# Sixteen modulation groups of a streaming encoder layer, moved from attention into the projections

## The edit

The sixteen groups are multiplied and added at the end of steps 1, 2, 3, 4 and 7 of chunks 1 and 2 (two, one, two, one, two groups), in bank 6, and at step 7 in bank 7. Their weights go into three buffers: two are columns 1536 to 2047 of the keys (eight rows of 512 bytes per partition each), one is the end of the values; the first three are loaded in steps 5 to 7 of chunk 0. The forget columns of chunks 2 and 3 and the head transposes of tiles 4 and 8 get a wait for the add of the group before them. The ones column of the values is set in two parts.

```diff
--- before.py
+++ after.py
@@ -144,6 +144,8 @@
     z = Zone(130560, 179968)
     kT = z((NH, S), BF16)
     Vaug = z((NT, NH, 65), BF16)
+    wa_late = [kT[:, :, 1536 + 256 * i:1792 + 256 * i] for i in range(2)]
+    wa_late.append(arena[:, 175808 // 4:179904 // 4].bitcast(BF16).rearrange("p (k c) -> p k c", k=8))
     z = Zone(130560, 179968)
     wa8 = [z((8, 256), BF16) for _ in range(8)]
     z.at = 130560
@@ -192,7 +194,6 @@
     z = Zone(ZB, 212736)
     kc_, vc_ = z((4, 512), BF16), z((4, 512), BF16)
     Pf, PTs = z((32, 16), F32), z((4, 4, 32), BF16)
-    wa1 = z((8, 256), BF16)
     sacc = z((4, 256), F32)
     clf, spost, Ecache = z((4, 8, NH), F32), z((4, 8, NH), F32), z((4, 8, NH), F32)
     en32, PTn = z((4, 4, 2, 16), F32), z((4, 4, 2, 16), BF16)
@@ -252,6 +253,12 @@
     W_ORDER = (0, 1, 2, 4, 3, 5, 6, 7)
 
 
+    LATE = {}
+    for j in (1, 2):
+        for s, gs in ((1, (0, 1)), (2, (2,)), (3, (3, 4)), (4, (5,)), (7, (6, 7))):
+            LATE[j, s] = [8 * j + g for g in gs]
+
+
 
     att, block_end = [], {}
     for j in range(4):
@@ -286,7 +293,6 @@
     LN_C = {conv_end(j, 3) + 7 + 2 * c: (j, c) for j in range(5) for c in range(4)}
     CAT = {block_end[j, 2 * a + 1] + 2: (j, a) for j in range(4) for a in range(4)}
     UNIT = {18 + 15 * w: w for w in range(8)}
-    MODS = {9 + 8 * g: 8 + g for g in range(16)}
     LAST = NB + 4
 
     def sum_bank(t):
@@ -355,6 +361,8 @@
                     store_kv(4 * j + c)
                 if t is not None and t <= 16:
                     load_x(t)
+            if j == 2:
+                e.wait_ge(*at("mod_mm", 22))
             if j < 3:
                 zero_rows(j + 1)
         e.wait_ge(*at("u", 3, 3))
@@ -464,7 +472,7 @@
         e.wait_ge(*at("mod", 7))
         e.wait_ge(*at("h_hi", 3))
         e.wait_ge(*at("h_lo", 3))
-        e.memset(Vaug[:, :, :, 64:65], 1.0).then_inc(*sig("v_one"))
+        e.memset(Vaug[:, 0:12, :, 64:65], 1.0).then_inc(*sig("v_one"))
 
         def head_gain(i):
 
@@ -496,14 +504,28 @@
             if i < 16:
                 if i == 0:
                     e.wait_ge(*at("v_one"))
+                if i == 12:
+                    e.wait_ge(*at("mod_mm", 23))
+                    e.memset(Vaug[:, 12:16, :, 64:65], 1.0).then_inc(*sig("v_one.late"))
+                    e.wait_ge(*at("v_one.late"))
                 e.tensor_copy(out=Vaug[:, i, :, 0:64], in_=vout.rearrange("p (h d) -> p h d", h=NH)).then_inc(
                     *sig("pool.V", i))
             else:
                 e.tensor_copy(out=Vnew[0:R], in_=vout[0:R]).then_inc(*sig("pool.V", i))
 
+        def load_wa(g):
+            if g >= 11:
+                e.wait_ge(*at("mod_mm", g - 3))
+            e.dma_start(out=wa_late[g % 3], in_=I["w_ada"][g]).then_inc(*sig(f"wa_late{g % 3}", g, by=16))
+
         for j in range(5):
             nxt = tiles_of[j + 1] if j < 4 else []
             for s in range(8):
+                if j == 0 and s >= 5:
+                    load_wa(3 + s)
+                for g in LATE.get((j, s - 1), LATE.get((j - 1, 7), []) if s == 0 else []):
+                    if g + 3 <= 23:
+                        load_wa(g + 3)
                 for c, t in enumerate(nxt):
                     if steps_of(j)[0][c] == s:
                         tree(t, sqx, "xsq", "")
@@ -518,11 +540,6 @@
                             in0=delta.unsqueeze(1).to_broadcast([128, 32, 32]),
                             in1=conv_wG[:, 32 * c:32 * c + 32].unsqueeze(2).to_broadcast([128, 32, 32]),
                             op=ALU.mult).then_inc(*sig("tap_w", c))
-
-        def load_wa(g):
-            if g > 8:
-                e.wait_ge(*at("mod_mm", g - 1))
-            e.dma_start(out=wa1, in_=I["w_ada"][g]).then_inc(*sig("wa_next", g, by=16))
 
         def load_cache(w):
             if w > 0:
@@ -539,7 +556,6 @@
         e.wait_ge(*at("h_hi", 16))
         e.wait_ge(*at("qk_t", 16))
         e.wait_ge(*at("u", 4, 3))
-        load_wa(8)
         load_cache(0)
         for n in range(LAST):
             for j, c in conv_done.get(n, []):
@@ -572,8 +588,6 @@
                     e.wait_ge(*at("s_pool.post", k + 1))
                     e.tensor_tensor(out=spost[:, :, k], in0=spost[:, :, k + 1], in1=clf[:, :, k + 1], op=ALU.add).then_inc(
                         *sig("s_pool.post", k))
-            if n in MODS and MODS[n] < 23:
-                load_wa(MODS[n] + 1)
             if n == conv_end(4, 3) + 1:
                 e.wait_ge(*at("cv", 4, 3))
                 for hh in range(2):
@@ -972,6 +986,11 @@
                         *sig("qn", i))
                     if s > 4:
                         heads_k(i - 1)
+                for g in LATE.get((j, s), []):
+                    mod_add(g, 7 if s == 7 else 6)
+                    if g == 19:
+                        e.wait_ge(*at("mod", 19))
+                        scale_rows(A2, 4, n2gT, "A2")
 
         def sample_heads():
 
@@ -1012,11 +1031,6 @@
                     e.wait_ge(*at("pool.V", 16))
                 e.tensor_scalar(out=yf[:, c, 0:n_], in0=bank(6)[:, 0:n_], scalar1=conv_bT[:, c:c + 1], scalar2=None,
                                 op0=ALU.add).then_inc(*sig("yf", j, c))
-            if n in MODS:
-                mod_add(MODS[n], 7)
-                if MODS[n] == 19:
-                    e.wait_ge(*at("mod", 19))
-                    scale_rows(A2, 4, n2gT, "A2")
             if n in ST:
                 j = ST[n]
                 n_ = chunks[j][1]
@@ -1240,6 +1254,7 @@
                 e.wait_ge(*at("consts_b"))
             if i in (4, 8):
                 e.wait_ge(*at("rstd_act.ln", i + 5))
+                e.wait_ge(*at("mod", 2 * i + 5))
             for src, b in ((Qs, 5), (Ks, 6)):
                 for h in range(NH):
                     m = e.transpose(out=bankb(b)[0:70, 128 * h:128 * h + 128], in_=src[i % 2][:, h, :], identity=identb)
@@ -1253,6 +1268,8 @@
                 e.wait_ge(*at("w_f"))
             if j < 4:
                 e.wait_ge(*at("rstd_act.ln", 4 * j + 3))
+                if j >= 2:
+                    e.wait_ge(*at("mod", 8 * j - 1))
             else:
                 e.wait_ge(*at("aug_dve.cum", 3))
             for c, i in enumerate(tiles_of[j]):
@@ -1288,6 +1305,10 @@
                                                             else ("vout", t - 5) if c == 0
                                                             else ("qT", t - 6) if c == 1 else ("aug_dve.cum", j) if c == 2
                                                             else ("rstd_act.ln", t - 1)))
+                for i, g in enumerate(LATE.get((j, s), [])):
+                    freed = ("mod", g - 1) if i > 0 or s in (2, 3, 4) else ("kT", 4 * j - 1) if s == 1 else (
+                        "rstd_act.ln", 4 * j + 7)
+                    modulation(g, wa_late[g % 3], (f"wa_late{g % 3}", g), 7 if s == 7 else 6, freed)
 
 
 
@@ -1406,9 +1427,6 @@
                                qz[:, a, w // 2].rearrange("p c d -> p (c d)"), True, True)
                 m.then_inc(*sig("s_sc", w))
                 last = ("s_act.P", w)
-            if n in MODS:
-                modulation(MODS[n], wa1, ("wa_next", MODS[n]), 7, last)
-                last = ("mod", MODS[n])
             if n in ST:
                 j = ST[n]
                 w = chunks[j][1]
```

## The program it belongs to

```python
sh1, sc1, g1, sh2, sc2, g2 = split(silu(c) @ w_ada + b_ada, 6)    # w_ada: 1024 x 6144
h = rmsnorm(x, norm1_g) * (1 + sc1) + sh1
u_a, u_g, q, k, v, f = split(h @ w_in)
u = u_a * sigmoid(u_g)
q, k = rmsnorm per head (q), rmsnorm per head (k)
logf = log_sigmoid(f + b_f)
attn = forgetting_attention(q, k, v, logf)       # causal; samples also see a cache of 1024 frames
conv_out = silu(layernorm(depthwise_conv(u, width 31)))
x = x + g1 * (concat(conv_out, attn) @ w_out)
h = rmsnorm(x, norm2_g) * (1 + sc2) + sh2
x = x + g2 * ((silu(h @ w_gate) * (h @ w_up)) @ w_down)
```

## Baseline

| what | us or share |
|---|---|
| median of three runs | 1161.27 us |
| span of the profiled execution (slowest core) | 1158.5 us |
| mean granted TensorE clock, median of each die | 0.953 and 0.958 |
| TensorE matmul busy | 980.6 us (85%) |
| VectorE busy | 413.1 us (36%) |
| ScalarE busy | 441.7 us (38%) |
| GpSimd busy | 189.4 us (16%) |
| TensorE busy in 150 to 200 us, a chunk of the projections | 40.22 of 50 us |
| TensorE busy in 460 to 500 us, attention | 31.51 of 40 us |

### One profiled run, no edit

The page is one execution under the profiler, slowest core; times in us unless marked ns, Lnnn a source line. Parts: engine busy times, 40 slices in busy tenths (PEclk is TensorE's granted clock), DMA queues, the critical chain, the costliest instruction groups (busy, mean ns, idle before and its releaser), DMA issues.

```text
span 1158.5 us, 20882 instructions; the slowest of 8 cores (1150.0 to 1158.5 us)
## 1 busy us (share of the span) xinstructions
PE 980.6 (85%) x7400; PEld 496.2 (43%) x7400; DVE 413.1 (36%) x792; ACT 441.7 (38%) x779; POOL 189.4 (16%) x271
## 2 busy tenths in 40 slices
PE   0367778798687878795698979999999999999998
PEld 0223334354344344343355554444444444444453
DVE  2665565654234452425246652222222222111111
ACT  2145656555255776776725561111111111000000
POOL 2225354533422313131000000000000000000000
PEclk9989899999799889797999999999999999999999
DMA  8985423124776666460793212394222220422311
GB/s 276 302 239 138 110 91 92 64 74 66 119 140 126 125 118 140 83 91 6 192 265 130 83 73 37 55 161 95 37 37 37 37 37 1 172 99 90 131 55 55
DMA packets 59477, 123.96 MB, mean 107 GB/s; under 512 B 21104, under 2 KB 33904, under 8 KB 55280
## 3 DMA queue, kind: packets, MB, share of 16 engines
q1 hardware_dynamic: 51600, 82.15, 23.3%
q0 software_dynamic: 7200, 36.29, 18.4%
q10 hardware_dynamic: 576, 4.19, 1.2%
HBM read 122.98 MB, written 26.33 MB: 129 GB/s over the span
## 4 chain that ended last, share of the span: by engine, by line
PE 62%; ACT 14%; DVE 9%; issue 8%; DMA 2%; SPq 2%; POOL 2%; ACTq 1%; DVEq 0%; POOLq 0%
PE ps L1169 61%; ACT arena L732 3%; DVE arena L821 2%; ACT arena L636 2%; DVE arena L958 2%; ACT arena L672 1%; DMA arena<-xt 1%; ACT arena L618 1%; DMA arena<-arena 1%; ACT arena L681 1%; SPq L395 1%; ACT arena L656 1%; ACT arena L780 1%; DVE arena L1013 1%; POOL arena L455 1%
## 5 line engine op out<-in xcount | busy, mean ns | idle before, releaser
L1169 PE MATMUL ps<-arena 128*128 128x512 bf16 (+9 forms) x7064 | 961.2, 306 | 149.4 <-DVE arena L839 28.7
L1169 PEld LDWEIGHTS ps<-arena 128*128 128x128 bf16 (+3 forms) x7064 | 476.3, 105 | 626.7 <-issue 273.8
L732 ACT ACTIVATE arena<-ps 128x1024 bf16<-128x1024 f32 (+1 forms) x160 | 139.1, 893 | 81.3 <-PE ps L1169 79.6
L793 ACT ACTIVATE arena<-ps 128x512 f32<-128x512 f32 (+1 forms) x110 | 57.4, 522 | 250.1 <-PE ps L1169 249.3
L1142 DVE TENSOR_TENSOR arena<-ps,arena 128x512 bf16<-128x512 f32 (+1 forms) x110 | 63.6, 596 | 243.1 <-PE ps L1169 242.9
L1161 DVE SCALAR_TENSOR_TENSOR arena<-ps,arena 128x512 f32<-128x512 f32 x32 | 23.9, 750 | 127.7 <-PE ps L1169 119.2
L587 POOL DMA_DIRECT2D arena<-w_gu x11 | 5.8, 529 | 385.6 <-PE ps L1169 385.6
L636 ACT ACTIVATE arena<-arena 128x128 bf16<-128x128 f32 x112 | 46.1, 482 | 50.9 <-DVE arena L821 50.9
L821 DVE TENSOR_TENSOR arena<-arena 128x1024 f32<-128x1024 f32 (+1 forms) x34 | 44.6, 1313 | 47.3 <-ACT arena L629 47.3
L478 POOL TENSOR_TENSOR arena<-arena 128x512 f32<-128x512 f32 (+1 forms) x34 | 35.4, 1042 | 82.2 <-ACT arena L684 82.2
L828 DVE TENSOR_SCALAR arena<-arena 128x128 bf16<-128x128 f32 x112 | 36.0, 384 | 3.8 <-DVE arena L821 0.9
(11 more groups left out here) (112 smaller groups left out, 492.4 us busy)
## 6 DMA issues: line engine op xcount, KB each, us to landing
arena<-xt SPq DMA_DIRECT2D x32, 512.0 KB, 11.7
arena<-w_gu POOLq DMA_DIRECT2D x11, 1024.0 KB, 8.8
arena<-arena SPq DMA_DIRECT2D x256, 33.8 KB, 3.8
arena<-w_ada POOLq DMA_DIRECT2D x16, 512.0 KB, 7.0
x_scratch<-arena SPq DMA_DIRECT2D x16, 512.0 KB, 4.6
arena<-x_scratch SPq DMA_DIRECT2D x16, 512.0 KB, 6.5
yp<-arena SPq DMA_DIRECT2D x32, 256.0 KB, 2.1
arena<-w_ada ACTq DMA_DIRECT2D x4, 1024.0 KB, 15.8
```

What stands on the lines that cost most here:

```text
L732: e.activation(out=PT[n % 3][:, 0:w], in_=bank(pair(n), 1024)[:, 0:w], func=AF.Exp).then_inc(*sig("pt", n))
L793: e.activation(out=sil[k % 2][:, 0:n], in_=bank(bank_of("gate", f, ci))[:, 0:n], func=AF.Silu).then_inc(*sig("sil", f, ci))
L1169: return e.matmul(out=out, lhsT=lhsT, rhs=rhs, start=start, stop=stop, skip_group_check=True)
```

## Measured

Slower: a run takes 1.2% more time than it did.

The changed kernel takes 1173.5 us (median of four runs, 1171.36 to 1176.41) against 1160.66 us for the kernel before, a ratio of 1.0122 with a 95% interval of 1.0098 to 1.0147. The prediction was 1158 us, so the sign of the change was forecast wrong; the time itself lies just inside the predicted range, which ended at 1174 us. Medians are over all executions, ratios and intervals over the fast ones alone (in some executions of any of these kernels the cores of a die get a lower clock and run some per cent longer), so a ratio is not the quotient of two medians.

What follows compares the result with a forecast made beforehand. The prediction took TensorE's stream to bound attention and an alternating ScalarE-VectorE chain to bound the projections of chunks 1 and 2. It summed 1161 - 17 (attention) + 14 (projections) = 1158 us, range 1144 to 1174 us.

Steps and rivals of the forecast that it cites:

- What bounds the stages: Attention: the TensorE stream sets the time; projections of chunks 1 and 2: an alternating ScalarE-VectorE chain does, leaving TensorE idle time.
- Attention gives back 17 us: Attention: about -17 us, from 8.9 us of matmuls leaving and 12 us of waits, less 4 us taken back.
- 12 of the 13.6 us: Attention: transposes of its result waited 13.6 us for the modulation's add; 12 us of that counted as saved.
- ScalarE's exponentials take back 4 us: Attention: exponentials already hold TensorE for 25.9 us and were let take back 4 us of the gain.
- The waits inside a chunk (steps 1 and 3) cost 1 us per chunk: Projections, steps 1 and 3: second group holds TensorE about 3 us, mostly hidden before ScalarE's next channels; 1 us per chunk.
- The passage from the last step of a chunk into the next costs 5 us, twice: Projections, step 7: forget columns start behind heads copy, second group and its add, delaying the next chunk's first channels; 5 us, twice.
- The loads cost 2 us: Projections: weights of the moved groups arriving late, in pieces of rows, add perhaps 2 us.
- The sum: Whole kernel: 1161 us before, -17 us in attention, +14 us in projections, giving 1158 us.
- late weights at ten steps: Projections: loads land after second groups need them, holding TensorE, then the alternating chain, at ten steps; 1172 us, no separate chance.

## Afterwards

### Why the prediction was wrong

**The main cause.** The change costs time because TensorE waits for VectorE's small add of the modulation: between the two groups that a step puts into the same bank, and before the forget columns. VectorE does the add at the end of the step, in its order, so 0.34 us of work holds TensorE for up to 5.13 us, and the channel matmuls behind most of these waits then run at 1.2 GHz. With both groups side by side in the bank and one wait fewer the kernel took 1165.17 us; with the adds of the last step moved forward too it took 1157.94 us, against 1173.5 us for the change as made. In the projections these two steps gave back 6.2 and 9.6 of the 24.1 us lost (medians of the eight cores). The cause of the other 8.3 us stays open in part; with the adds moved forward, waits for weights that land late came to 0.9 to 4.0 us on the eight cores.

**What bounds the stages: right in the main.** The prediction had a chain that alternates between ScalarE and VectorE set the time in the projections, with slack on TensorE that would take up most of the moved matmuls. With the waits between groups gone, the first steps of a chunk took the groups added there without any loss. But the whole was not free: with the waits shortened as far as the runs went, the projections still took 8.3 us more than before, and attention's gain of 15 us paid for that (ratio to before 0.9969, 0.9941 to 0.9998).

**Attention gives back 17 us: nearly right in size, with one step wrong.** It gave 14.8 us. The prediction counted 12 of the 13.6 us in which the transposes waited for the add, since "the transposes then wait only for older results". They do, but the 8.2 us wait reappeared a little later as 7.56 us, because the exponential that the values need stood behind layer-norm work on ScalarE, which itself waited 5.68 us for VectorE, before the change as after it. The prediction let ScalarE's exponentials take back 4 us; it was 11.1 us (TensorE's waits for them went from 26.9 to 38.0 us on core 7). On that core attention became 14.9 us shorter: TensorE was busy 8.4 us less and idle 6.5 us less, of which the add's waits gave 13.5 us, the exponentials took 11.1 us, and all other waits together gave the remaining 4 us.

**The waits inside a chunk (steps 1 and 3) cost 1 us per chunk: mis-sized.** The prediction saw that a second group waits for VectorE to end its step, counted about 3 us of wait, and argued that the next channels were not wanted until later anyway. The waits were 2.27 and 2.99 us at step 1 of the two chunks, and 2.99 us at step 3. Most of it would have been absorbed: with the same waits kept but filled with matmuls, these steps lost 1.6 us per chunk. But on core 7 the 16 channel matmuls behind the first wait took about 6 us, not 3.6 us, most of them at a granted clock of 0.50. The steps lost 4.3 us in chunk 1 and 3.3 us in chunk 2 there, 7.6 us where 2 were counted (6.6 us by the medians of the cores). The wait at step 3 of chunk 1, 2.99 us too, left the clock at 1.00 and cost nothing. With the waits between two groups removed the granted clock stayed at 1.00 (core 7, 132 to 139 us) and the loss was zero.

**The passage from the last step of a chunk into the next costs 5 us, twice: right place, mis-sized.** The prediction named the wait there, for the last step's second group and its add, and its 5 us are close to the lengths measured (5.13 and 4.24 us on core 7). The two passages cost 7.5 and 8.6 us, 16.1 us where 10 were counted. A term for the clock was missing from the sum: 13 or 14 matmuls started 0.43 us apart instead of about 0.22 us, some 3 us each time. When TensorE was kept busy between the two groups of a step by matmuls whose results nobody reads, the kernel fell to 1168.07 us, although it did more, and the passages cost 5.8 and 6.3 us (medians of the cores).

**The loads cost 2 us: mis-sized on some cores, and in another place.** They were expected to come late. In the change as made TensorE waited for none of them in chunks 1 and 2, on any core; instead a store of the values in chunk 0 landed late beside the first three (the copy behind it waited 6.97 us on core 7, where it had waited 2.48 us). With an eighth of the bytes this wait was gone, yet the kernel took 1171.03 us, not clearly apart from 1173.5 us.

**The sum.** Predicted -17 + 14; the medians of the cores show -14.8 + 24.1 = +9.3 us, and the slowest cores of the two profiles are 14.3 us apart (1158.5 and 1172.8 us). The steps that failed are the waits' cost in the projections, where nothing was counted for the lower clock behind them, and to a lesser part what the exponentials take back in attention. The way to the slower side that the prediction called strongest, late weights at ten steps, was not the one taken: its time, 1172 us, is close to what was measured, but by luck: no core waited for weights in the change as made, and with an eighth of the bytes the kernel was hardly faster.

Why the second group had to wait at all: both groups wrote the same columns of one bank. The Trainium skill (PSUM — Partial Sum Buffer, "PSUM bank collisions raise a hardware error") says that two engines must not be in one bank at once even at different columns, so TensorE's writes and VectorE's reads are to be ordered by bank. No run here shows a collision. The cheap form that keeps to it writes both groups first and reads both after, which is the form that measured 1165.17 us.

On the clock, rows first: on core 7 of the changed kernel TensorE had a granted clock of 1.00 from 132 to 138.2 us, was idle for 2.2 us, and got 0.50 from 140.4 us; at the end of the chunk it was idle for 5.0 us and got 0.50 until 197.8 us. The Trainium skill (TensorE: Matmul & The Clock Gate, "What's actually happening") says that the clock is gated by how busy the array has lately been and has these two levels. By that rule, the trace agrees: both levels stand in its rows, the lower one behind idle time. So a wait on TensorE can be paid twice, once as idle time and once at the lower clock.

### What to carry to other kernels

Moving work into an engine's idle time is free only if it brings no wait with it: ask at which place of the other engine's order its answer stands, and put all writes to a shared bank ahead of all reads of it. A wait of 2 to 5 us on TensorE may have to be priced with the matmuls behind it at half the clock (here about 3 us more at the worst places, nothing behind one wait of 2.99 us), also where the chain seems to have slack. And a wait that the change removes is worth only what the next engine in line leaves: look at what that engine is waiting for at the same moment.

### What the runs showed that was not expected

- The granted clock fell to 0.50 behind an idle stretch of 2.2 us, but not behind one of 2.9 us at step 3 of the same chunk. On core 7 it also fell with the wait filled, from 1.00 to 0.50 at about 192 us, behind small bursts of eight-column matmuls with idle stretches of 0.36 and 0.61 us before them (29 and 13 matmuls started in 190 to 192 us, busy 0.73 and 1.00 us of each us). There TensorE was counted busy and lost its clock; on the other seven cores of that profile it didn't.
- Unread matmuls made the kernel faster: 88 more of them took it to 1168.07 us, against 1173.5 us.
- Cores with the same program differ in chunk 0. The same copy was delayed by 4.5 us on core 7 and by 0.9 us on core 2 of the changed kernel's profile, and not at all on core 7 in two other profiles with the same loads.
- The page's chain of after gives 8% of the span to the queue that issues the convolution's copies in attention, 1% before. TensorE's own waits for those copies on core 7 didn't grow (6.9 us before, 5.4 us after). No run looked into whether that queue now limits attention.
